# Output-projection weights: cast while loaded, in place of a bfloat16 copy in DRAM

## The edit

The DRAM copy, its 16 transfers and its semaphore are gone. Block 0 is loaded and cast straight from `w_out` by four DMAs on GpSimd's queue, behind the ring load for step ("yz", 1, 3), in the second half of the gates. Blocks 1 to 3 are loaded and cast on the same queue when the last branch projection has ended; the `x` tiles stay on SyncE's queue.

```diff
-    wob_d = nc.dram_tensor("w_out_bf", [4, 128, KC * 512], BF16, kind="Internal").ap()
...
         for i in range(4, len(WORDER)):
             ring(i)
-            if i < 20:
-                ob, c_ = (i - 4) // 4, slice((i - 4) % 4 * 2048, ((i - 4) % 4 + 1) * 2048)
-                eng.dma_start(out=wob_d[ob][:, c_], in_=wout_d[ob][:, c_]).then_inc(*up("dwc", ob if i % 4 == 3 else (ob, i), 16))
             if WORDER[i] == ("gB", 0):
                 pool.wait_ge(*of("wn", 127))
                 eng.dma_start(out=P2[0], in_=win_d[CHUNK["kB"] + 1]).then_inc(*up("dwx", 0, 16))
+            if WORDER[i] == ("yz", 1, 3):
+
+                for q in range(4):
+                    eng.dma_start(out=WO[0][q], in_=wout_d[0][:, q * 2048:(q + 1) * 2048].rearrange(
+                        "p (k c) -> p k c", k=4)).then_inc(*up("dwo0", q, 16))
+        pool.wait_ge(*of("pj", ("z", 63)))
+        eng.dma_start(out=VR[:, 0:8192], in_=wout_d[1]).then_inc(*up("dwo1", 0, 16))
+        eng.dma_start(out=VR[:, 8192:16384], in_=wout_d[2]).then_inc(*up("dwo2", 0, 16))
+        eng.dma_start(out=KXR, in_=wout_d[3]).then_inc(*up("dwo3", 0, 16))
...
-        sp.wait_ge(*of("oc", 127))
-        for ob in range(4):
-            sp.wait_ge(*of("dwc", ob))
-        for q in range(4):
-            eng.dma_start(out=WO[0][q], in_=wob_d[0][:, q * 2048:(q + 1) * 2048].rearrange("p (k c) -> p k c", k=4)).then_inc(*up("dwo0", q, 16))
...
         sp.wait_ge(*of("pj", ("z", 63)))
-        eng.dma_start(out=VR[:, 0:8192], in_=wob_d[1]).then_inc(*up("dwo1", 0, 16))
         for ts in range(4, NX):
             x_tile(ts)
-        eng.dma_start(out=VR[:, 8192:16384], in_=wob_d[2]).then_inc(*up("dwo2", 0, 16))
-        eng.dma_start(out=KXR, in_=wob_d[3]).then_inc(*up("dwo3", 0, 16))
```

More of the change, by code:

```diff
@@ L36 @@
         "sm", "xb", "vd", "kv", "ns", "wn", "sg", "oc", "qd", "ep", "kp", "rp", "sw", "ro", "mm", "mg", "ad", "rd",
-        "dc0", "dc1", "dng", "drope", "dcid", "dv0", "dv1", "dvb", "daug", "dk1", "dwx", "dwc", "dfg", "dlast",
+        "dc0", "dc1", "dng", "drope", "dcid", "dv0", "dv1", "dvb", "daug", "dk1", "dwx", "dfg", "dlast",
         "dt0", "dt1", "dt2") \
```

## The computation

```python
u = rms_norm(h, norm_g[l])
z = u @ w_in[l]
...
# A: 8 heads, two softmax maps of 64 dims each, map 0 minus lam times map 1, ALiBi bias
oa = diff_attention(aq, ak, av, lam, slopes)
oa = rms_norm(oa, a_subln_g[l]) * (1.0 - lam_init)
oa = oa.transpose(0, 2, 1, 3).reshape(B, S, A_WIDTH) * jax.nn.silu(ag)
...
# B: 8 query heads on 2 key heads of 128 dims, axial rotary positions
ob = gqa_attention(bq, bk, bv)
ob = ob.transpose(0, 3, 1, 2, 4).reshape(B, S, B_WIDTH) * jax.nn.silu(bg)
ya = oa @ w_proj_a[l]
yb = ob @ w_proj_b[l]
ga, gb = jnp.split(jax.nn.sigmoid(gm), N_BRANCHES, axis=-1)
h = h + (ga * ya + gb * yb) @ w_out[l]
return rms_norm(h, final_g)
```

## Where the time went without the edit

| what | value |
|---|---|
| time, median of 3 runs | 2653.42 us |
| runs, lowest and highest | 2632.15 and 2706.71 us |
| time of the profiled execution | 2629.29 us |
| its span on the slowest core | 2627.3 us |
| spans of the eight cores | 2576.5 to 2627.3 us |
| busy: TensorE, VectorE, ScalarE | 86%, 47%, 47% of the span |
| chain that ended last | PE 54%, DMA 13%, DVE 12%, issue 10%, ACT 8% |
| copies `w_out_bf<-w_out` | 16, issued from 272.1 to 829.6 us |
| reads `<-w_out_bf` | issued at 1746 to 1748 us, and at 2398 to 2401 us |

### Profiler output for the unedited kernel

One profiled execution on the slowest core, in us unless ns is written; L12 is line 12 of the kernel. 1 busy time (PEld: TensorE's weight loads), 2 busy tenths in 40 slices (PEclk: granted clock), 3 DMA queues, 4 the chain that ended last, 5 costly groups with the idle time before them and its releaser, 6 DMA issues.

```text
span 2627.3 us, 35563 instructions; the slowest of 8 cores (2576.5 to 2627.3 us)
## 1 busy us (share of the span) xinstructions
PE 2265.0 (86%) x11501; PEld 1134.7 (43%) x11728; DVE 1225.7 (47%) x2141; ACT 1232.4 (47%) x2396; POOL 93.1 (4%) x170
## 2 busy tenths in 40 slices
PE   1489878688868888769888999899999999999998
PEld 0245444344434444334344554444444444444443
DVE  1132566576756777765656666622212212112343
ACT  1131667587867888766556777731111111111222
POOL 0000000000000000000000000000000000000000
PEclk9799999899989999989899999999999999999999
DMA  9983685856667455458568998854444444446173
GB/s 152 117 183 82 104 110 100 97 97 106 111 89 121 89 105 105 73 97 132 97 118 129 153 151 150 149 117 81 81 75 73 72 79 80 81 73 225 63 220 133
DMA packets 598243, 293.71 MB, mean 112 GB/s; under 512 B 569520, under 2 KB 569904, under 8 KB 590768
## 3 DMA queue, kind: packets, MB, share of 16 engines
q1 hardware_dynamic: 574544, 203.73, 40.7%
q0 software_dynamic: 23520, 87.70, 21.4%
HBM read 219.68 MB, written 25.17 MB: 93 GB/s over the span
## 4 chain that ended last, share of the span: by engine, by line
PE 54%; DMA 13%; DVE 12%; issue 10%; ACT 8%; SPq 1%; DVEq 1%; ACTq 0%
DMA wt<-p 10%; PE psA L497 8%; PE psB L497 8%; PE psB L377 8%; ACT p L603 5%; PE psB L387 4%; PE psA L556 4%; PE psB L556 4%; PE psB L515 4%; PE psA L515 4%; PE psB L399 3%; PE psA L437 3%; PE psA L459 2%; DVE p L754 2%; DMA u<-p 2%
## 5 line engine op out<-in xcount | busy, mean ns | idle before, releaser
L603 ACT ACTIVATE p<-psA 128x1024 bf16<-128x1024 f32 x768 | 780.5, 1019 | 385.1 <-DMA wt<-p 135.6
L377 PE MATMUL psB<-u,wr 128*128 128x512 bf16 x2537 | 659.8, 384 | 20.7 <-ACT tmp L631 11.4
L437 PE MATMUL psA<-kx,qx 128*128 128x512 bf16 (+5 forms) x1207 | 319.7, 353 | 114.6 <-ACT p L603 114.2
L377 PEld LDWEIGHTS psB<-u,wr 128*128 128x128 bf16 x2624 | 253.7, 98 | 308.3 <-issue 37.7
L497 PE MATMUL psB<-u,wr 128*128 128x512 bf16 x1004 | 225.0, 379 | 3.7 <-DVE p L801 2.7
L497 PE MATMUL psA<-u,wr 128*128 128x512 bf16 x1005 | 225.2, 379 | 1.0
L437 PEld LDWEIGHTS psA<-kx,qx 96*128 96x128 bf16 (+1 forms) x1216 | 114.7, 99 | 230.4 <-issue 144.5
L758 DVE TENSOR_TENSOR p<-p 128x2048 bf16<-128x2048 bf16 x128 | 156.9, 1225 | 13.3
L497 PEld LDWEIGHTS psB<-u,wr 128*128 128x128 bf16 x1024 | 100.1, 98 | 123.0 <-issue 2.7
L497 PEld LDWEIGHTS psA<-u,wr 128*128 128x128 bf16 x1024 | 100.2, 98 | 120.6
L603 ACT ACTIVATION_READ_ACCUMULATOR p<-psA 128x1 f32 x768 | 150.6, 196 | 0.0
(11 more groups left out here) (180 smaller groups left out, 2694.7 us busy)
## 6 DMA issues: line engine op xcount, KB each, us to landing
wr<-w_in POOLq DMA_DIRECT2D x105, 512.0 KB, 5.4
wt<-x SPq DMA_DIRECT2D x16, 1024.0 KB, 6.7
wr<-w_proj POOLq DMA_DIRECT2D x32, 512.0 KB, 5.3
u<-x SPq DMA_DIRECT2D x10, 1024.0 KB, 6.6
out<-u SPq DMA_DIRECT2D x9, 1024.0 KB, 8.6
w_out_bf<-w_out POOLq DMA_DIRECT2D x16, 512.0 KB, 9.1
wt<-p SPq DMA_TRANSPOSE x256, 4.4
vr<-w_out_bf SPq DMA_DIRECT2D x2, 2048.0 KB, 21.3
```

The costliest lines, as they stand in the source:

```text
L377: r = eng.matmul(PS[BANK[x]][:, :], lhsT=w[:, kc, :], rhs=u_tokens(kc, x[2] * BS, BS), start=(kc == 0), stop=(kc == KC - 1))
L437: return eng.matmul(ps[:, c0:c1], lhsT=QX[m][0:hi, q0:q0 + 128], rhs=KX[h % 2][m][0:hi, k0 + c0:k0 + c1], **flags)
L603: eng.activation(out=dst[:, half * 1024:(half + 1) * 1024], in_=pair(i), func=AF.Exp, scale=float(scale), accum_out=asum(T, m, half)).then ...
```

## Expected

The prediction took the loop of scores, exponentials and transposes to bind in branch A and TensorE at the output projection. 30 us won less 4 us lost gave 26 us saved, a little more against the median: 2618 us, range 2588 to 2645.

## Measured

Change in run time: -2.4%.

The changed kernel took 2562.73 us (median of 4 runs, 2561.35 to 2563.53), beside 2642.78 us for the kernel before (2626.9 to 2706.71). The ratio is 0.9758, interval [0.9722, 0.9793]: 2.4% faster. Some executions were slow, those with one die at a lower clock and the one of 2706.71 us here; the ratios, and the times given further on, leave them out.

What follows compares the result with a forecast made beforehand.

Steps and rivals of the forecast that it cites:

- 30 us won in branch A: Branch A: removing 16 copies saves 45 us of waiting; TensorE and VectorE take back part, so 30 us is counted.
- 4 us lost at the end: Output projection: block 1 lands just in time if shared evenly, 9 us late behind all x tiles; 4 us counted.
- the price of a copy: Branch A: ScalarE's idle time with copies minus that without, (47.1 - 18.7) / 10 = 2.8 us for each copy.
- The discount: Branch A: TensorE and VectorE take back part of the 45 us of waiting, leaving 30 us.
- the 45 us: Branch A: waiting that the 16 removed copies cost at 2.8 us each.
- The path: Branch A: the loop of scores, exponentials and transposes binds, ScalarE's exponentials standing idle 47.1 us between 400 and 800 us.
- the load of block 0 among the gates: Gates: block 0 rides where the DMA engines have room and should cost nothing.

## Afterwards

### Why the prediction was wrong

The forecast was 2618 us in a range of 2588 to 2645 us, by 30 us won in branch A and 4 us lost at the end. Measured were 2562.73 us: 83 us won there, and 9 to 15 us lost at the end. Faster by over 2% had been given a chance of 0.16.

**Main cause.** The 16 casting copies of `w_out` delayed the DMA transposes of the probabilities. With the copies alone put back into the changed kernel, the ratio to the kernel before rose from 0.9758 to 1.0072, about 83 us, and ScalarE's wait for the transposes between 270 and 860 us from nothing to 82.0 us on the slowest core.

**The step that failed: the price of a copy.** The prediction took the 18.7 us that ScalarE waited for transposes between 840 and 1240 us as what ring loads cost without copies, and so put a copy at (47.1 - 18.7) / 10 = 2.8 us. That stretch was not such a reference. Its three waits, in the kernel before, were these (start of the exponential that waited, in us; the wait in brackets):

```profile
848.49 1.02 ACT L603 ACTIVATE p<-psA 128x1024 bf16<-128x1024 f32 x1 [8.04 <-DMA wt<-p]
1171.45 1.02 ACT L603 ACTIVATE p<-psA 128x1024 bf16<-128x1024 f32 x1 [6.66 <-DMA wt<-p]
1177.54 1.02 ACT L603 ACTIVATE p<-psA 128x1024 bf16<-128x1024 f32 x1 [3.97 <-DMA wt<-p]
```

The first ends behind the last copy, issued at 829.6 us, and is part of the copies' price. The other two end 17 and 23 us after branch B's first scores (1154.2 us). The changed kernel has the same two, 6.42 and 4.00 us, 17 and 23 us after its own first scores of branch B (1074.6 us), so they belong to the change of branch and not to ring loads. Between 400 and 800 us, where the copies lay, ScalarE waits for no transpose at all in the changed kernel, with the same ring loads. The right reference was zero: 79.6 us of ScalarE's waits before 860 us, over 16 copies, are 5.0 us each.

**The discount was wrong too.** A third of the 45 us was taken off because TensorE and VectorE would take it back. They did not: the time of the copies' stretch, between the same two ring loads of both kernels, fell by 83.4 us, a little more than the waits. While transposes were late everything stood still (some 13 us at a time, as between 385 and 398 us), and TensorE started again at a granted clock of 0.51.

**What was right.** The path was named rightly: the loop in branch A with the transposes in it, and copies that get in their way. So was the load of block 0 among the gates, put at no cost: between branch A's ring load ("g", 6) and the end of the branch projections the kernel took 1502.6 us before and 1500.0 us after.

**The end** was put at a loss of 4 us, by block 1 landing late; it cost 9 to 15 us, by another transfer. Block 1 came just in time, after 21.8 us. The `x` tiles came late, up to 57.2 us after their issue, since all three blocks, 6 MB, were in a second queue beside them. The sizes in the prediction would have shown it: three blocks at 12 us and eight 1 MB transfers at about 3 us each fill the DMA engines for 60 us, and they were full from 2317 to 2375 us, against some 35 us before. The prediction asked only when block 1 would be there. With blocks 2 and 3 issued only behind the seventh group of the output projection, the loss was gone on five of eight cores: 228.8 to 229.2 us from the issue of block 1 to the end, as before.

The Trainium skill, page "DMA: Bandwidth & Descriptors", section "Queues, rings and completion order", says that each DMA engine takes turns between the queues that have work for it. The trace agrees as far as it goes: with the blocks in a queue of their own, blocks and tiles advanced together, and an `x` tile issued before block 1 landed 52.7 us after its issue, 30 us behind block 1. At what grain they alternate no run here shows.

### What to carry to other kernels

A transfer that nothing waits for is not free where another transfer is on the path of a tight loop: ask what shares the DMA engines with it and how much slack each has. Its price depends on the place as well as on the bytes: the same 16 copies cost about 83 us right behind ring loads, about 52 us where ten of them went out with the transpose that closes a pair of tiles, and about 22 us where all went out with the one that opens it (ratios 1.0072, 0.9954, 0.9843 against 0.9758, of some 2635 us). The last figure is within the noise of the ratios, but the stretch with the copies, by core, puts the three in the same order. And before a price is read off as the difference of two stretches, look at each single wait of the one that is to be the reference.

### What the runs showed of the hardware

- A casting copy of 512 KB from DRAM to DRAM landed in 9.1 us (median of the 16 before), a casting load of the same size into SBUF in 5.4 us.
- With the copies issued together with the transposes of three tiles of each head, odd and even cores parted: with tiles 2, 4 and 12 a copy took 8.8 to 9.2 us on the even cores and 11.6 to 12.0 us on the odd ones (medians), and the spans were 2510.3 to 2556.5 us and 2567.7 to 2576.8 us; with tiles 2, 5 and 11 a copy took 8.3 to 8.7 us and 11.1 to 11.6 us. With the copies behind the ring loads, as in the kernel before, all eight cores had 8.8 to 9.1 us. The cause is not shown.
- While DMA transposes ran beside two loads and two copies, full DMA engines moved only 65 to 77 GB/s between 380 and 390 us.
